# Expert weights in two transfers a piece, and an earlier copy of the first piece's value weights

## The chip, the core and the metric

The kernel runs on one core of a Trainium2 chip. The metric is the device time of one execution in microseconds (us), the median of several runs. Engines: TensorE (PE) multiplies matrices, VectorE (DVE) and ScalarE (ACT) do elementwise work, GpSimd (POOL) a few small steps and the indirect gathers, and SyncE (SP) issues most transfers (DMA) from HBM to the on-chip memory. The transfers run on 16 DMA engines.

## What is computed

Two layers of a decoder trunk on 256 tokens of width 1024. Each layer adds to the residual stream h a mix of three head groups, a cross attention, and a feed-forward part. Layer 0 has a dense feed-forward part; layer 1, which matters here, has eight experts of inner width 2816 of which each token uses two:

```python
def swiglu(x, w_up, w_down):
    g, v = jnp.split(x @ w_up, 2, axis=-1)
    return (jax.nn.silu(g) * v) @ w_down

logits = x2 @ w_router
top_val, top_idx = lax.top_k(logits, 2)
gate = softmax(top_val)
# for each expert e: rows of the tokens that chose it
y = swiglu(x_rows, w_up[e], w_down[e]) * gate_of_row
# h += sum over a token's two experts of y
```

All weights are float32. The experts' weights are 277 MB, every one of which is read once.

## The kernel before, in words

Everything up to layer 1's cross attention runs first, in about the first 600 us. Then the router decides, and for each expert up to 80 (CAP) token rows are gathered by matrix products with a one-hot matrix (`gather`, L2588; `gather_half` at L1827 takes each half out of PSUM into `xg`).

An expert's weights are cut into 22 pieces (HT), each of 128 inner columns. A piece is 128 partitions x 3072 float32 values: 1024 gate values, 1024 value values, 1024 down values, so 12 KB in each partition. The pieces live in 13 places: eleven in `ring`, one in `extra`, and one, piece 20 (PARTED), in three unrelated tensors (`sqx`, `bcl`, `memT`). Pieces 0 to 8 and 9 to 17 of an expert share nine places (CYCLE = 9); 18, 19, 20, 21 have one each. `place(t)` and `part(t, n)` say where a piece and its third n (0 gate, 1 value, 2 down) are.

For each piece, DVE copies the gate third to a fixed place (`stage_gate`, L1838) and the value third (`stage_value`, L1842), and ACT the down third (`stage_down`, L1011). PE reads only the staged copies (`up_gate`, `up_value`, L2613 and L2616, line L2609 in the profile; `down`, L2619, line L2626). Between the up and the down products ACT takes a tanh (L1018) and DVE does two steps (L1886, L1891). PE's order is: gate and value of piece 0, then for each t gate of t, down of t-1, value of t.

Each place has a semaphore in `moe_full`, which a landed transfer raises by 16; `expert_in` (L458) waits for it to reach the count of the turn before any copy is made. IN_TWO names the pieces 1 and 3, whose first filling comes in two transfers.

SP issues all weight transfers in one order. The first 13 pieces are loaded before the router, as places come free in the earlier stages (`first`, L566). After that `refill` (L552) goes through the pieces: it waits until both the value third and the down third of the piece that lay in the place have been copied (`value_staged`, `down_staged`), then issues one transfer of the whole piece through `fill`, or three for piece 20. `rows_out` writes an expert's output rows to HBM, between refills. POOL reads them back at the end (L1133 to L1141), into places that the last pieces have left; it waits for the semaphores of pieces 20 and 21 too.

On DVE, ahead of the experts' loop, stand these steps in this order (L1846 to L1853): the choice of expert 0's rows (`choose`), the gate copy of piece 0, the tokens' gates (L1789 to L1793), both gather halves (L1830), the value copy of piece 0 (L1844), the table of positions (L1795) and the test for overflow (L1804). `xg_ready` is signalled at the end of the second gather half; PE's first expert product waits for it.

Of the kernel before, what the change touches and what calls it, by code (L numbers as in the profile page):

```python
# [36 lines left out]
FF, E, TOPK = 2816, 8, 2  # L37
HT = FF // P
# [18 lines left out]
HS_ORDER = [4, 5, 6, 7, 2, 3, 8, 9, 0, 1, 10]  # L57
NHS, HSW = len(HS_ORDER), (UPW + DNW) // 2
CYCLE, PARTED, AHEAD = 9, 20, 3
IN_TWO = (1, 3)  # L60
RING = 6
DB = D // P

# [198 lines left out]
def trunk(nc, x, mem, w_in, w_small, w_x, w_out, t5_table, ffn_w, router, moe_w, par_cols, s5_lam, s5_bc,  # L262
          consts, t5_hot, bias_rows, y_rows, out):
    with ExitStack() as ctx:
        sem = Sems(nc, ctx)
# [1 line left out]
        plan_banks(banks)  # L267
        slot_full = [sem[f"slot{s}_full"] for s in range(SLOTS)]
        slot_free = [sem[f"slot{s}_free"] for s in range(SLOTS)]
        moe_full = [sem[f"moe{s}_full"] for s in range(NHS + 2)]  # L270

        def sb(name, shape, dt=F32):
            return ctx.enter_context(nc.sbuf_tensor(name, shape, dt))
# [11 lines left out]
        hs = ring[:].rearrange("p s n -> p (s n)").rearrange("p (s n) -> p s n", n=HSW)  # L285
# [159 lines left out]
        def place(t):  # L445
            t %= HT
            if t < 2 * CYCLE:
                return HS_ORDER[t % CYCLE]
            return {18: HS_ORDER[9], 19: NHS, PARTED: NHS + 1, 21: HS_ORDER[10]}[t]

        def part(t, n):
            if t == PARTED:
                return parted[n]
            if place(t) == NHS:
                return extra[:, 1024 * n:1024 * n + 1024]
            return hs[:, place(t), 1024 * n:1024 * n + 1024]

        def expert_in(eng, turn, t):  # L458
            full = moe_full[place(t)]
            if t == HT:  # L460
                eng.wait_ge(full, turn * 32 + 48)
            elif t < 2 * CYCLE:
                eng.wait_ge(full, turn * 32 + 16 * (t // CYCLE + 1 + (t % CYCLE in IN_TWO)))
            elif t == PARTED:
                eng.wait_ge(full, turn * 48 + 48)
            else:
                eng.wait_ge(full, turn * 16 + 16)

# [32 lines left out]
        def _(sp):  # L501
# [40 lines left out]
                    for c in range(CH):  # L542
                        item(f"ff{c}", ffn_w[c])

            def fill(t, piece):
                if t == PARTED:
                    for n in range(3):
                        sp.dma_start(part(t, n), piece[:, 1024 * n:1024 * n + 1024]).then_inc(moe_full[place(t)], 16)  # L548
                else:
                    sp.dma_start(extra[:] if place(t) == NHS else hs[:, place(t)], piece).then_inc(moe_full[place(t)], 16)  # L550

            def refill(turn, e, ts):  # L552
                for t in ts:
                    n = t - 12 if t < CYCLE else t - 8 if t < 2 * CYCLE else t - 21
                    sp.wait_ge(sem["value_staged"], turn * HT + n)
                    sp.wait_ge(sem["down_staged"], turn * HT + n)
                    fill(t, moe_w[bass.ds(e, 1), t].rearrange("o p n -> p (o n)") if not isinstance(e, int) else moe_w[e, t])

            def rows_out(e):
                for g in range(2):  # L560
# [3 lines left out]
                  .then_inc(sem["y_written"], 16)  # L564

            def first(t, n0=0, n1=3):  # L566
                if t == PARTED:
                    for n in range(n0, n1):
                        sp.dma_start(part(t, n), moe_w[0, t][:, 1024 * n:1024 * n + 1024]).then_inc(moe_full[place(t)], 16)
                else:  # L570
                    slot = extra if place(t) == NHS else hs[:, place(t)]
                    sp.dma_start(slot[:, 1024 * n0:1024 * n1], moe_w[0, t][:, 1024 * n0:1024 * n1]).then_inc(moe_full[place(t)], 16)

            last = L - 1
            first(19)
# [62 lines left out]
        def _(act):  # L638
# [370 lines left out]
            act.activation(ex, lg, ACT.Exp).then_inc(sem["r_exp"], 1)  # L1009

            def stage_down(turn, t):  # L1011
                expert_in(act, turn, t)
                act.activation(st_down, part(t, 2), ACT.Copy).then_inc(sem["down_staged"], 1)  # L1013

            def expert(turn, at, s, last=False):
# [34 lines left out]
        def _(pool):  # L1050
# [79 lines left out]

            pool.wait_ge(sem["rows_known"], 1)
            pool.wait_ge(sem["y_written"], 16 * (E - 1) + 1)
            for r, (slot, count) in enumerate(((place(PARTED), 48 * E), (place(HT - 1), 16 * E))):  # L1133
                pool.wait_ge(moe_full[slot], count)
                for i in range(NT):
                    pool.wait_ge(sem["value_staged"], (E - 1) * HT + CYCLE + 1 + 2 * r + i)
                    pool.wait_ge(sem["down_staged"], (E - 1) * HT + CYCLE + 1 + 2 * r + i)
                    pool.indirect_dma_start(  # L1138
                        out=returned[r][i], out_offset=None, in_=y_rows.rearrange("e c d -> (e c) d"),
                        in_offset=bass.IndirectOffsetOnAxis(ap=row_of[:, 2 * r + i:2 * r + i + 1], axis=0))\  # L1140
                        .then_inc(sem[f"y_returned{2 * r + i}"], 16)  # L1141
# [3 lines left out]
        def _(dve):  # L1145
# [690 lines left out]
            GATES_AT, PICK_AT = 2, 8  # L1836

            def stage_gate(turn, t):  # L1838
                expert_in(dve, turn, t)
                dve.tensor_copy(st_gate, part(t, 0)).then_inc(sem["gate_staged"], 1)  # L1840

            def stage_value(turn, t):  # L1842
                expert_in(dve, turn, t)
                dve.tensor_copy(st_value, part(t, 1)).then_inc(sem["value_staged"], 1)  # L1844

            choose(lambda i: pos[:, i, 0:1])  # L1846
            stage_gate(0, 0)
            gates_of_tokens()
            for g in range(2):
                gather_half("", g)  # L1850
            stage_value(0, 0)
            fill_table()
            overflow()  # L1853

            def rows_of_ranks():
# [911 lines left out]
```

## Time and profile before

| | us |
|---|---|
| median of 3 runs | 1253.61 (1252.09 to 1255.91) |
| the profiled execution | 1255.73 |
| its span, first to last instruction | 1253.8 |
| PE busy in it | 1224.1 (98%) |
| DVE busy | 706.9 (56%) |
| ACT busy | 423.4 (34%) |
| mean transfer rate over the span | 288 GB/s |
| largest transfers | 158 of 1536 KB to `ring`, 8 to `extra`, 3 x 8 of 512 KB to the parts of piece 20 |

How to read it: the profile is of one execution, taken on the chip. Times of single rows are from the span's start. PE's busy time is of pipelined instructions and says little on how near PE is to its limit. "DMA" is the mean busy share of the 16 DMA engines, and "GB/s" what they moved. A wait is ended by a releaser; what matters is the releaser that comes last on the chain that ends last. A "packet" of the DMA view is one row of a transfer (one partition's stretch), or one of the 16 tiny ones that report a transfer's end.

### The profile page before, as it was taken

What the parts mean: (1) busy time and instruction counts of PE and PEld (TensorE: products, weight loads), DVE (VectorE), ACT (ScalarE), POOL (GpSimd) and SP (SyncE); (2) the same over time, 40 slices, a digit from 0 to 9 for tenths busy, and PEclk for the clock granted to TensorE, in tenths of its full rate; (3) what the DMA queues carried; (4) which work ended last, traced back from release to release, by engine and by line L of the source; (5) the groups of instructions that cost most, each with busy time, mean ns of one, the idle gap of its engine ahead of it and who ended that gap; (6) DMA issues with size and microseconds to landing.
All of it is one profiled execution on the core that took longest, in us unless ns stands there. A gap on an engine that the chain in (4) does not pass through costs nothing.

```text
span 1253.8 us, 48989 instructions
## 1 busy us (share of the span) xinstructions
PE 1224.1 (98%) x21590; PEld 1042.5 (83%) x21590; DVE 706.9 (56%) x1639; ACT 423.4 (34%) x877; POOL 100.7 (8%) x161
## 2 busy tenths in 40 slices
PE   7999999999999999999999999999999999999997
PEld 5755567788877775557799999999999999999986
DVE  6876536557866376644555555545455554554545
ACT  5516423001002142733233333333333334333332
POOL 1270110000000055011000000000000000000001
PEclk9999999999999999999999999999999999999999
DMA  9521025253451543515799999999999999999995
GB/s 373 223 93 68 1 101 217 101 202 135 168 196 74 218 188 139 206 52 193 295 418 426 424 426 425 426 427 424 426 427 427 424 427 424 427 427 424 427 423 195
DMA packets 36571, 360.97 MB, mean 288 GB/s; under 512 B 4163, under 2 KB 5827, under 8 KB 11548
## 3 DMA queue, kind: packets, MB, share of 16 engines
q1 hardware_dynamic: 33776, 354.86, 68.6%
q10 hardware_dynamic: 2156, 3.19, 0.7%
q0 software_dynamic: 576, 2.10, 0.5%
q8 instruction: 37, 0.61, 0.2%
q14 instruction: 26, 0.21, 0.0%
HBM read 356.77 MB, written 3.36 MB: 287 GB/s over the span
## 4 chain that ended last, share of the span: by engine, by line
PE 80%; DMA 9%; DVE 2%; SPq 1%; ACT 1%; issue 0%; POOL 0%; DVEq 0%; ACTq 0%
PE bank L2609 25%; PE bank L1951 18%; PE bank L2626 12%; DMA ring<-moe_w_dram 9%; PE bank L2554 6%; PE bank L2323 4%; PE bank L2311 2%; PE bank L1959 2%; PE bank L2595 2%; PE bank L2252 1%; PE bank L2340 1%; SPq L548 1%; PE bank L2645 1%; PE bank L2132 1%; PE bank L2059 0%
## 5 line engine op out<-in xcount | busy, mean ns | idle before, releaser
L2609 PE MATMUL bank<-R,ring 128*64 128x80 f32 x11264 | 427.3, 233 | 7.6 <-DVE ring L1840 5.5
L2609 PEld LDWEIGHTS bank<-R,ring 128*64 128x64 f32 x11264 | 404.6, 137 | 15.4 <-DVE ring L1840 13.0
L1951 PE MATMUL bank<-ring 128*128 128x128 f32 (+2 forms) x1760 | 284.5, 321 | 1.6 <-ACT ring L668 0.9
L1951 PEld LDWEIGHTS bank<-ring 128*128 128x128 f32 x1760 | 239.9, 191 | 49.1 <-issue 36.6
L2626 PE MATMUL bank<-zz,ring 128*64 128x80 f32 x5632 | 224.7, 233 | 0.0
L1013 ACT ACTIVATE ring<-ring 128x1024 f32<-128x1024 f32 x160 | 169.1, 1057 | 134.4 <-PE bank L2626 134.4
L2626 PEld LDWEIGHTS bank<-zz,ring 128*64 128x64 f32 x5632 | 207.9, 137 | 0.0
L1891 DVE SCALAR_TENSOR_TENSOR zz<-zz,bank 128x80 f32<-128x80 f32 x176 | 41.9, 238 | 162.8 <-PE bank L2609 161.7
L1840 DVE COPY ring<-ring 128x1024 f32<-128x1024 f32 x160 | 110.0, 688 | 27.7 <-DMA ring<-moe_w_dram 27.4
L1018 ACT ACTIVATE sqx<-bank 128x80 f32<-128x80 f32 x176 | 41.7, 237 | 222.4 <-PE bank L2609 221.8
L1844 DVE COPY ring<-ring 128x1024 f32<-128x1024 f32 x160 | 109.8, 686 | 0.2 <-DVE R L1830 0.2
L1886 DVE SCALAR_TENSOR_TENSOR zz<-sqx,bank 128x80 f32<-128x80 f32 x176 | 41.8, 238 | 91.8 <-ACT sqx L1018 91.1
L2554 PE MATMUL bank<-ring,zz 128*128 128x512 f32 x176 | 79.0, 592 | 0.0
L2554 PEld LDWEIGHTS bank<-ring,zz 128*128 128x128 f32 x176 | 31.8, 190 | 32.0 <-issue 31.8
L2323 PE MATMUL bank<-ring 128*128 128x512 f32 x128 | 56.1, 594 | 0.0
L1138 POOL DMA_INDIRECT ring<-y_rows_dram,row_of x4 | 4.7, 1185 | 628.3 <-ACT ring L1013 627.3
L2323 PEld LDWEIGHTS bank<-ring 128*128 128x128 f32 x128 | 23.8, 190 | 27.8 <-issue 27.7
L1005 ACT ACTIVATE sqx<-xn 128x256 f32<-128x256 f32 x22 | 9.2, 416 | 90.3 <-DVE xn L1687 90.3
L1001 ACT ACTIVATE xn<-bank 128x128 f32<-128x128 f32 x22 | 6.1, 275 | 80.0 <-PE bank L1951 80.0
L2311 PE MATMUL bank<-ring,R 128*128 128x256 f32 (+1 forms) x96 | 31.7, 459 | 0.0
L705 ACT ACTIVATE ring<-ring,nmx 128x128 f32<-128x128 f32 (+1 forms) x64 | 28.3, 445 | 8.6 <-DVE nmx L1572 8.1
L1062 POOL TENSOR_TENSOR rs<-rs,cst 128x1 f32<-128x1 f32 (+4 forms) x34 | 30.5, 897 | 2.8
(352 smaller groups left out, 1118.0 us busy)
## 6 DMA issues: line engine op xcount, KB each, us to landing
ring<-moe_w_dram SPq DMA_DIRECT2D x158, 1536.0 KB, 22.3
ring<-ffn_w_dram SPq DMA_DIRECT2D x11, 3072.0 KB, 10.1
ring<-w_in_dram SPq DMA_DIRECT2D x6, 2048.0 KB, 7.2
extra<-moe_w_dram SPq DMA_DIRECT2D x8, 1536.0 KB, 23.7
ring<-w_out_dram SPq DMA_DIRECT2D x4, 2048.0 KB, 8.1
ring<-w_small_dram SPq DMA_DIRECT2D x2, 3072.0 KB, 10.2
ring<-w_x_dram SPq DMA_DIRECT2D x2, 3072.0 KB, 11.0
ring<-w_in_dram SPq DMA_DIRECT2D x2, 2144.0 KB, 15.1
```

The source lines that it names most:

```text
L1013: act.activation(st_down, part(t, 2), ACT.Copy).then_inc(sem["down_staged"], 1)
L1018: act.activation(eth, pb[0][:, 0:CAP], ACT.Tanh, scale=0.5).then_inc(sem["e_tanh"], 1)
L1840: dve.tensor_copy(st_gate, part(t, 0)).then_inc(sem["gate_staged"], 1)
L1844: dve.tensor_copy(st_value, part(t, 1)).then_inc(sem["value_staged"], 1)
L1886: dve.scalar_tensor_tensor(es[t % 2], eth, 1.0, pb[0][:, 0:CAP], ALU.add, ALU.mult).then_inc(sem["e_half"], 1)
L1891: dve.scalar_tensor_tensor(eT, es[t % 2], 0.5, pb[1][:, 0:CAP], ALU.mult, ALU.mult).then_inc(sem["e_gated"], 1)
L1951: i = pe.matmul(out_ap, a, b, start=(k == 0), stop=(k == n - 1))
L2311: e = pe.matmul(ps(nm)[:, 0:c1 - c0], memg[:, k, P * i:P * i + P], wkv[:, k, c0:c1], start=(k == 0), stop=(k == KT - 1))
L2323: e = pe.matmul(ps(nm)[:], xT[:, k, P * i:P * i + P], w[:, k], start=(k == 0), stop=(k == KT - 1))
L2554: e = pe.matmul(pb[4 + g][:], hT[:, t % 2, P * (g // 2):P * (g // 2) + P], w[:, mt, 512 * (g % 2):512 * (g % 2) + 512], start=(t == 0), st ...
L2609: e = pe.matmul(pb[out_bank][c0:c0 + 64, 0:CAP], half[:, P * k + c0:P * k + c0 + 64], xg[:, k], start=(k == 0), stop=(k == KT - 1), tile_p ...
L2626: e = pe.matmul(o[c0:c0 + 64], st_down[:, P * b + c0:P * b + c0 + 64], eT, start=False, stop=last, tile_position=(0, c0), skip_group_check ...
```

## The change

The semaphore of a place becomes two, one for the gate and value thirds and one for the down third. A refill becomes two transfers, each with its own wait: gate and value (8 KB in each partition) once the old value third has been copied, and down (4 KB) once the old down third has been copied. For piece 20 it stays three transfers, the first two on one semaphore. In the first filling each third comes as a transfer of its own. DVE's copies wait for the first semaphore and ACT's for the second. POOL's waits at the end are for the down semaphores. On DVE, the value copy of piece 0 moves up to stand right behind its gate copy, and the table is filled between the two gather halves.

```diff
-        moe_full = [sem[f"moe{s}_full"] for s in range(NHS + 2)]
+        part_full = [[sem[f"moe{s}_{part}_full"] for part in ("up", "down")] for s in range(NHS + 2)]
...
-        def expert_in(eng, turn, t):
-            full = moe_full[place(t)]
+        def expert_in(eng, turn, t, n):
+            full, in_two = part_full[place(t)][n], 16 * (n == 0)
             if t == HT:
-                eng.wait_ge(full, turn * 32 + 48)
+                eng.wait_ge(full, turn * 32 + 48 + in_two)
             elif t < 2 * CYCLE:
-                eng.wait_ge(full, turn * 32 + 16 * (t // CYCLE + 1 + (t % CYCLE in IN_TWO)))
-            elif t == PARTED:
-                eng.wait_ge(full, turn * 48 + 48)
+                eng.wait_ge(full, turn * 32 + 16 * (t // CYCLE + 1) + in_two)
+            elif t == PARTED and n == 0:
+                eng.wait_ge(full, turn * 32 + 32)
+            elif n == 0:
+                eng.wait_ge(full, turn * 16 + 16 + in_two)
             else:
                 eng.wait_ge(full, turn * 16 + 16)
...
             def refill(turn, e, ts):
                 for t in ts:
                     n = t - 12 if t < CYCLE else t - 8 if t < 2 * CYCLE else t - 21
+                    piece = moe_w[bass.ds(e, 1), t].rearrange("o p n -> p (o n)") if not isinstance(e, int) else moe_w[e, t]
+                    full = part_full[place(t)]
                     sp.wait_ge(sem["value_staged"], turn * HT + n)
+                    if t == PARTED:
+                        for m in range(2):
+                            sp.dma_start(part(t, m), piece[:, 1024 * m:1024 * m + 1024]).then_inc(full[0], 16)
+                    else:
+                        slot = extra if place(t) == NHS else hs[:, place(t)]
+                        sp.dma_start(slot[:, 0:2048], piece[:, 0:2048]).then_inc(full[0], 16)
                     sp.wait_ge(sem["down_staged"], turn * HT + n)
-                    fill(t, moe_w[bass.ds(e, 1), t].rearrange("o p n -> p (o n)") if not isinstance(e, int) else moe_w[e, t])
+                    sp.dma_start(part(t, 2), piece[:, 2048:3072]).then_inc(full[1], 16)
...
             def first(t, n0=0, n1=3):
...
+                for n in range(n0, n1):
+                    sp.dma_start(part(t, n), moe_w[0, t][:, 1024 * n:1024 * n + 1024]).then_inc(part_full[place(t)][n // 2], 16)
...
-            for r, (slot, count) in enumerate(((place(PARTED), 48 * E), (place(HT - 1), 16 * E))):
-                pool.wait_ge(moe_full[slot], count)
+            for r, t in enumerate((PARTED, HT - 1)):
+                pool.wait_ge(part_full[place(t)][1], 16 * E)
...
             choose(lambda i: pos[:, i, 0:1])
             stage_gate(0, 0)
+            stage_value(0, 0)
             gates_of_tokens()
-            for g in range(2):
-                gather_half("", g)
-            stage_value(0, 0)
+            gather_half("", 0)
             fill_table()
+            gather_half("", 1)
             overflow()
```

## Rows read from the trace of the kernel before

**Rows 1.** The page: DMA share in tenths and GB/s, 40 slices of the span

```profile
DMA  9521025253451543515799999999999999999995
GB/s 373 223 93 68 1 101 217 101 202 135 168 196 74 218 188 139 206 52 193 295 418 426 424 426 425 426 427 424 426 427 427 424 427 424 427 427 424 427 423 195
```

**Rows 2.** Windows: stretch, length, each engine's busy time, then clock, DMA share, GB/s

```profile
650.00:1225.00 575.00, 569.29 (x16054) 561.19 (x16052) 294.94 (x713) 216.11 (x338) 0.00 (x0) 1.00 1.01 426
1200.00:1228.00 28.00, 25.52 (x698) 24.34 (x692) 12.71 (x29) 9.80 (x15) 0.00 (x0) 1.00 1.01 423
```

**Rows 3.** The chain of waits in expert 0: start, length, what

```profile
644.58 2.21 PE bank L2609 x64
646.79 1.11 PE bank L2626 x32
```

**Rows 4.** The chain of waits at the end of the span

```profile
1176.25 58.69 DMA ring<-moe_w_dram x2
...
1234.96 0.70 DVE ring L1840
```

**Rows 5.** Windows: the last weights

```profile
1230.00:1234.00 4.00, 3.77 (x110) 3.61 (x106) 1.88 (x5) 1.29 (x2) 1.61 (x1) 1.00 0.07 29
```

**Rows 6.** The page, DMA issues: tensor, count, KB each, median us from issue to landing

```profile
ring<-moe_w_dram SPq DMA_DIRECT2D x158, 1536.0 KB, 22.3
```

**Rows 7.** DMA view, packets of 800:840, 510:512, 1140:1142 and 1058:1060

```profile
DMA packets 1561, 17.07 MB, mean 427 GB/s; under 512 B 172, under 2 KB 172, under 8 KB 172
...
DMA packets 117, 0.84 MB, mean 422 GB/s; under 512 B 14, under 2 KB 14, under 8 KB 14
...
DMA packets 215, 0.83 MB, mean 414 GB/s; under 512 B 23, under 2 KB 23, under 8 KB 210
...
DMA packets 211, 0.81 MB, mean 404 GB/s; under 512 B 22, under 2 KB 22, under 8 KB 207
```

**Rows 8.** Windows: the first refills

```profile
614.00:625.00 11.00, 9.67 (x258) 9.09 (x256) 6.36 (x18) 1.99 (x5) 0.00 (x0) 0.98 0.54 193
```

**Rows 9.** Timeline of SP's queue: start, length, line, what; refills 1, 2, 3

```profile
616.34 0.35 SPq L550 DMA_DIRECT2D ring<-moe_w_dram  x1
...
622.76 0.34 SPq L550 DMA_DIRECT2D ring<-moe_w_dram  x1
...
626.06 0.33 SPq L550 DMA_DIRECT2D ring<-moe_w_dram  x1
```

**Rows 10.** Timeline of DVE and ACT around expert 0's start; brackets: idle before

```profile
608.83 1.04 ACT L1013 ACTIVATE ring<-ring 128x1024 f32<-128x1024 f32 x1
...
610.45 0.69 DVE L1840 COPY ring<-ring 128x1024 f32<-128x1024 f32 x1
...
612.95 0.49 DVE L1830 TENSOR_TENSOR R<-bank,par 128x320 f32<-128x320 f32 x1 [1.11 <-PE bank L2595]
614.81 0.49 DVE L1830 TENSOR_TENSOR R<-bank,par 128x320 f32<-128x320 f32 x1 [1.37 <-PE bank L2595]
615.46 0.69 DVE L1844 COPY ring<-ring 128x1024 f32<-128x1024 f32 x1 [0.16 <-DVE R L1830]
...
618.01 0.24 DVE L1886 SCALAR_TENSOR_TENSOR zz<-sqx,bank 128x80 f32<-128x80 f32 x1 [0.62 <-DVE flag L1806]
...
618.91 0.69 DVE L1844 COPY ring<-ring 128x1024 f32<-128x1024 f32 x1
...
621.48 1.06 ACT L1013 ACTIVATE ring<-ring 128x1024 f32<-128x1024 f32 x1 [0.96 <-PE bank L2626]
```

**Rows 11.** Timeline of POOL and DVE in the tail

```profile
1232.24 1.61 POOL L1138 DMA_INDIRECT ring<-y_rows_dram,row_of  x1 [627.34 <-ACT ring L1013]
...
1237.68 1.29 DVE L1878 SCALAR_TENSOR_TENSOR h<-ring,R,h 128x1024 f32<-128x1024 f32 x1 [1.15 <-DMA ring<-y_rows_dram,row_of]
```

**Rows 12.** Timeline of SP's queue: the longest issue

```profile
1193.96 9.61 SPq L548 DMA_DIRECT2D memT<-moe_w_dram  x1
```

**Rows 13.** Transfers to one tensor of piece 20, all of the span

```profile
DMA to landing us min/median/max: 4.5/22.0/31.8
```

More of the change, by code:

```diff
@@ L59 @@
 CYCLE, PARTED, AHEAD = 9, 20, 3
-IN_TWO = (1, 3)
 RING = 6
@@ L543, in _ @@
                         item(f"ff{c}", ffn_w[c])
[L545 to L550, printed above, removed]
             def refill(turn, e, ts):
@@ L566, in first @@
             def first(t, n0=0, n1=3):
[L567 to L572, printed above, removed]
+                for n in range(n0, n1):
+                    sp.dma_start(part(t, n), moe_w[0, t][:, 1024 * n:1024 * n + 1024]).then_inc(part_full[place(t)][n // 2], 16)
             last = L - 1
@@ L1011, in stage_down @@
             def stage_down(turn, t):
-                expert_in(act, turn, t)
+                expert_in(act, turn, t, 1)
                 act.activation(st_down, part(t, 2), ACT.Copy).then_inc(sem["down_staged"], 1)
@@ L1838, in stage_gate @@
             def stage_gate(turn, t):
-                expert_in(dve, turn, t)
+                expert_in(dve, turn, t, 0)
                 dve.tensor_copy(st_gate, part(t, 0)).then_inc(sem["gate_staged"], 1)
             def stage_value(turn, t):
-                expert_in(dve, turn, t)
+                expert_in(dve, turn, t, 0)
                 dve.tensor_copy(st_value, part(t, 1)).then_inc(sem["value_staged"], 1)
```

## The prediction

> **What bounds the kernel now.** I read the page's forty slices first. From about 625 us on every slice moves 424 to 427 GB/s and the DMA row stands at 9 [rows 1]; there the experts run, and there most of the time goes. The windows say it sharper: over 650 to 1225 us the mean DMA share is 1.01 at 426 GB/s, while PE is "busy" too [rows 2]. So two resources look full, and the pace of each has to be compared. PE's chain in the early experts is 2.21 us of gate and value products and 1.11 us of down products, 3.32 us a piece [rows 3]. A piece is 128 rows of 12 KB, 1.573 MB, and at 426 GB/s lasts 3.69 us. PE is faster by 0.37 us a piece, and lives on the pieces loaded ahead; when those are used up the transfers set the pace. The chain of waits ends that way: 58.69 us of weight transfers in a row, then at 1234.96 the gate copy (L1840) of the last piece [rows 4]. From that copy to the span's end at 1253.8 are 18.8 us of tail. So the end is set by (a) when the stream of refills becomes continuous, (b) how long each piece occupies the stream, (c) how long after the last landing the tail runs. In (a) to (c) I cost the change.
>
> One refinement: the stream is done at about 1228, yet from 1230 to 1234 there are still 29 GB/s [rows 5], which is about 426/16: one of the 16 DMA engines is some 5 us behind, and the last piece is whole only when it is through. It works through the same rows as the others, so an addition per row reaches it fully.
>
> **(b) The seam inside a piece: the cost.** Today a refill is one transfer of 12 KB rows (158 of them go to the ring [rows 6]). The change makes it one of 8 KB rows and one of 4 KB rows. The bytes stay; the rows double. The trace shows all three sizes with the engines full, and with the counts I get the time of one row on one engine:
> - 12 KB: 800 to 840 us, 1561 packets of which 172 are the tiny ones at the ends of transfers, so 1389 rows; 40 us x 16 engines / 1389 = 0.4608 us [rows 7].
> - 8 KB: 510 to 512 us (the early value-and-down transfer of pieces 1 and 3), 117 - 14 = 103 rows; 32 / 103 = 0.3107 us [rows 7].
> - 4 KB: 1140 to 1142 us (piece 20, which already comes as three transfers), 215 - 23 = 192, of which 210 - 23 = 187 are 4 KB and 5 are 12 KB; (32 - 5 x 0.461) / 187 = 0.1588 us. 1058 to 1060 us: 185 of 4 KB and 4 of 12 KB, 0.1630 us [rows 7].
> 8 KB and 4 KB are 0.4695 us against 0.4608: 8.7 ns more a row, and with 8 rows per engine and piece 70 ns a piece. With 0.1630 it is 12.9 ns and 103 ns. For the low end I let the plain row be as slow as the slowest stretch, 423 GB/s in place of 427 [rows 2, 7]: 0.465, then 4.6 ns and 37 ns. I take 70: the 8.7 ns rest on the fuller of the two 4 KB stretches, and a seam much dearer than that would show as a far lower rate at 4 KB.
> How many pieces pay: 8 experts x 22 = 176 pieces, 13 are loaded ahead, 163 are refilled. Seven of these are piece 20, whose three transfers stay three. The first three refills I work out in (a). That leaves 153 pieces x 70 ns = +10.7 us (5.7 to 15.8). No stretch of the stream hides it, as the stream has no gap after 650 us. The pieces loaded ahead now come in three transfers, at most 17 ns a row more (0.14 us a piece); the DMA engines have idle slices there [rows 1], and the last of them is counted in (a) as nothing.
>
> The Trainium skill, page "DMA: Bandwidth & Descriptors", section "Rules for kernel authors", speaks against the change more strongly: it wants at least 1 MiB in a DMA, and the down part is half of that. Its section "Anatomy of one DMA" has a fixed cost of about 2.0 us beside bytes/436e3; exposed once a piece, by an estimate from that page, this would be some 306 us over 153 pieces. The trace has 512 KB transfers back to back at 404 to 414 GB/s [rows 7], so that cost is overlapped here.
>
> **(a) The stream starts earlier: the gain.** Between 614 and 625 us the DMA share is 0.54: 5.1 us of idle engines [rows 8]. These are the first refills. Refill 1 is issued at 616.34, refill 2 at 622.76, refill 3 at 626.06 [rows 9]; from there issues come every 3.3 us, faster than 3.69, and the queue never empties again.
> What held them. Refill 1 waits for the value copy of piece 0 (L1844 at 615.46), which stands behind both gather halves (L1830 at 612.95 and 614.81) although its gate copy ran at 610.45 [rows 10]. Moved to right behind the gate copy it runs at 611.1 to 611.8. The 0.69 us push the gate arithmetic from about 611.83 to 612.5, before the gather half at 612.95 can start: covered, with 0.4 us to spare. The table (0.9 us before, [rows 10] between L1844 and L1886) goes into the gap 613.44 to 614.81: covered, with 0.4 us. The down copy of piece 0 ran at 608.83. So refill 1 is issued at 612.0, and follows piece 21 without a gap.
> PE starts with the second gather half as before, but DVE is free sooner: before, it came to L1886 only at 618.01, held by value copy, table and overflow test; ACT's tanh is there at about 617.15. Then L1886 at 617.2, gate copy 1 0.8 us sooner, of which PE's start of piece 1 keeps 0.6 to 0.7 (it has the zero products to do).
> Refill 2 waited for both copies of piece 1: value at 618.91 to 619.60, down at 621.48 to 622.54 [rows 10]. Now 8 KB rows go when the value copy is done, 619.60 - 0.7 = 618.9; issued 619.05, data (0.8 us later, as refill 1 shows data from 617 on) 619.9 to 622.4. Down rows: copy done 621.85, issued 622.0, data 622.8 to 624.1. Refill 3: 8 KB part issued 622.9, data 624.1 to 626.6; down part issued 625.3, data 626.6 to 627.9. Before: refill 2 has data 623.6 to 627.3 and refill 3 to 631.0. The stream is ahead by 3.1 us, of which 0.7 come from the moved copy. SP takes the waits in order, so the down wait of a piece stands ahead of the next piece's first part; it costs nothing once there is a queue. Bounds: 0.7 if splitting brings nothing, 5.1 if all idle time goes.
> Because PE goes faster than the stream, everything it gains beyond this is lost at the next wait for data.
>
> **(c) The tail.** The gate copy of the last piece waits for 8 KB rows alone. They land 8 x 0.159 = 1.27 us before the down rows, which ACT needs only 3.2 us after. Piece 20's first wait also drops its third transfer. But DVE in the tail also waits for returned rows: POOL issues the first gather at 1232.24 behind piece 20's down part as before, and DVE adds it at 1237.68 [rows 11], ahead of L1886 of piece 21. That order is kept and does not move, so I take half: -0.6 us (0 to -1.3).
>
> **Sum.** -3.1 + 10.7 - 0.6 = +7.0 us. The profiled execution took 1255.73 us, 1.9 more than its span, and would take 1262.7; it lies 2.1 above the median 1253.61. For the median I say 1253.61 + 7.0 = 1260.6 us, slower by 0.56%.
>
> **Rivals.**
> - *The early refill does not come about* (SP's waits in order, or PE's start not moved): gain 0.7 for 3.1. 1253.6 + 10.7 - 0.7 - 0.6 = 1263.0. Against: the two copies are 2.9 us apart in [rows 10]. 0.10.
> - *A cheap seam with a full start gain*: 37 ns a piece and 4 us of start: 5.7 - 4 - 0.6 = +1.1, 1254.7. For: both are inside the bounds above. Against: both must come together. 0.17.
> - *Faster*: the 4 KB rows of a piece follow its 8 KB rows at no cost in a full queue (the 8 KB rows were counted in another stage), and the seam is free; then -3.1 - 0.6 = -3.7, 1249.9. It decides below 3.7 / 153 = 24 ns a piece. Against: piece 20 is in the full stream and is slower per byte. 0.09.
> - *The queue holds transfers, not bytes*: at 1193.96 one issue took 9.61 us [rows 12]; the next, at 1203.66, was used at 1234.96 [rows 4], so 31.3 / 3.69 = 8.5 pieces were outstanding. If it is their number that is limited, twice as many transfers leave half of that work in the queue, 16 us. If an issue then stays blocked longer than the queue lasts, the stream tears: each time some us; it decides from blocks of about 16 us on, and the longest seen is 9.61. With five tears of 2 us: 1270. 0.02.
> - *Fixed cost exposed*: the quickest 512 KB transfer to a part of piece 20 lands 4.5 us after its issue [rows 13], 1.27 of it data. If the other 3.2 us stood in the stream once a piece: 153 x 3.2 = 490, about 1750 us. Against: the 404 to 414 GB/s of [rows 7]. 0.01. (It is the mechanism that the skill's page above has in mind.)
>
> **How the numbers follow.** Forecast 0.61, the rivals 0.10, 0.17, 0.09, 0.02, 0.01. A measurement of this kernel can tell about 0.3%, 3.8 us, from no change. Slower by more: 0.61 + 0.10 + 0.02 + 0.01 = 0.74; within: 0.17; faster: 0.09. The range takes the low cost with the full start gain below, 5.7 - 5.1 - 0.6 = 0.0, and the high cost with the other terms as forecast above, 15.8 - 3.1 - 0.6 = +12.1: 1253.6 to 1265.7. Outside lie the faster case, the last two, and a little of the others.
>
> **What would show it.** The stretch 614 to 625 with a DMA share near 0.75 and a first refill issued at 612; 8 KB and 4 KB transfers in the experts at 417 to 420 GB/s where it was 426; the last gate copy about 7.6 us later less 1.3, at 1241; the tail at 19.5 us. Wrong would be the seam if the experts still move 426 GB/s; wrong would be the start if refill 3 has landed no sooner; and the whole view would be wrong if the last gate copy waits for PE and not for its transfer.

## The result, and the profile after

The changed kernel takes 1263.66 us, median of 4 runs (1261.38 to 1264.5), beside 1253.04 for the kernel before (4 runs, 1252.09 to 1255.91). The ratio is 1.008 [1.0065, 1.0095]: 10.6 us slower, where 7.0 was forecast. The profiled execution took 1261.38 us, its span is 1259.6. All ratios are of undisturbed executions: one of few_splits, below, took 4491 us, and the intervals leave it out.

The page of the kernel after: DMA share and GB/s in 40 slices, then packets, then the refills (count, KB each, median us to landing).

```profile
DMA  9521025254352534425999999999999999999995
GB/s 373 228 84 68 1 101 216 101 201 154 148 200 91 222 159 167 175 76 203 341 419 417 418 419 416 419 418 417 417 419 418 416 419 418 416 419 418 418 416 217
...
DMA packets 62204, 360.99 MB, mean 287 GB/s; under 512 B 7011, under 2 KB 8675, under 8 KB 38716
...
ring<-moe_w_dram SPq DMA_DIRECT2D x149, 1024.0 KB, 20.8
ring<-moe_w_dram SPq DMA_DIRECT2D x182, 512.0 KB, 19.2
```

Two things are to be seen against [rows 1, 6]. The slice in which the experts begin moves 341 GB/s where it moved 295: the stream is up sooner. And from 658 us on the slices stand at 416 to 419 where they stood at 423 to 427: there the stream gives it back, in 18 slices alike. The bytes of the whole kernel are the same.

Windows of the kernel after: the gather, the first refills, the experts, the last transfers (stretch, length, busy time of PE, weight load, DVE, ACT, POOL, then clock, DMA share, GB/s).

```profile
611.00:614.00 3.00, 2.03 (x60) 1.87 (x54) 2.73 (x12) 0.00 (x0) 0.00 (x0) 1.00 1.01 408
614.00:625.00 11.00, 10.56 (x292) 10.21 (x294) 5.59 (x15) 2.83 (x5) 0.00 (x0) 1.00 0.94 350
650.00:1225.00 575.00, 566.06 (x15910) 556.75 (x15908) 292.38 (x707) 214.26 (x335) 0.00 (x0) 1.00 1.02 418
1200.00:1228.00 28.00, 25.71 (x701) 24.47 (x696) 12.46 (x29) 10.00 (x15) 0.00 (x0) 1.00 1.02 417
1230.00:1234.00 4.00, 3.06 (x88) 2.90 (x86) 1.64 (x4) 1.06 (x1) 0.00 (x0) 1.00 1.03 417
```

The DMA share over 614 to 625 rose from 0.54 [rows 8] to 0.94, against 0.75 forecast (0.82 in after_again); the engines are as "full" as before (1.02 against 1.01 in [rows 2]) and yet move less, which is what more rows of the same bytes look like. At 1230 to 1234, where [rows 5] had 29 GB/s, the stream still runs.

The queue of SP at the first refills (start, length, line; L557 is the gate-and-value part, L559 the down part):

```profile
611.84 0.36 SPq L557 DMA_DIRECT2D ring<-moe_w_dram  x1
612.38 0.34 SPq L559 DMA_DIRECT2D ring<-moe_w_dram  x1
618.00 0.33 SPq L557 DMA_DIRECT2D ring<-moe_w_dram  x1
620.97 0.33 SPq L559 DMA_DIRECT2D ring<-moe_w_dram  x1
621.84 0.33 SPq L557 DMA_DIRECT2D ring<-moe_w_dram  x1
624.19 0.33 SPq L559 DMA_DIRECT2D ring<-moe_w_dram  x1
```

Against [rows 9], the first refill went out 4.5 us sooner (forecast 612.0), the second 4.8 us for its larger part (forecast 619.05), the third 4.2 us (forecast 622.9). Not all of this is the change. The gather of expert 0 on PE ran at 2.4 GHz here (granted clock 1.00 over 611 to 614 us) and took 2.44 us; in the kernel before it had 0.50, that is 1.2 GHz, and took 4.08 us. In after_again, a second profile of the changed kernel, it took 4.08 us too, and the three issues are at 613.02, 620.22 and 624.06.

The chain that ended last, at the end of the span:

```profile
1213.57 4.17 SPq L554
...
1217.79 1.83 SPq L559
...
1219.66 20.59 DMA ring<-moe_w_dram
...
1240.28 0.71 DVE ring L1838
...
1244.57 1.11 PE bank L2593 x32
1245.68 0.11 issue
1245.78 1.33 PE bank L2624 x32
...
1253.65 0.69 DVE h L1923
```

It ends as in [rows 4]: transfers, then the gate copy of the last piece (L1838), at 1240.28 where 1241 was forecast. From it to the copy of the output rows are 13.4 us, nearly all PE, and 19.3 us to the span's end (18.8 before, 19.5 forecast). The one new element, SP blocked in issues of 4.17 and 1.83 us, holds up no data: the stretch around it moves 417 GB/s.

### The profile page after: what moved, and what is told of

It is laid out like the page before. It is cut to its first block, busy times and chain, and to the rows that moved or that the text cites. A ratio compares the mean times of both kernels' runs of the same rounds, so it can differ in the third digit from the quotient of the medians.

```text
span 1259.6 us, 49250 instructions
## 1 busy us (share of the span) xinstructions
PE 1223.9 (97%) x21590; PEld 1040.9 (83%) x21590; DVE 706.4 (56%) x1639; ACT 423.8 (34%) x877; POOL 99.7 (8%) x161
## 4 chain that ended last, share of the span: by engine, by line
PE 70%; DMA 10%; SPq 9%; DVE 2%; issue 1%; ACT 0%; POOL 0%; DVEq 0%; ACTq 0%
PE bank L2607 19%; PE bank L1949 18%; DMA ring<-moe_w_dram 10%; PE bank L2624 9%; PE bank L2552 6%; PE bank L2321 4%; SPq L559 4%; SPq L557 3%; PE bank L2309 2%; PE bank L1957 2%; PE bank L2250 1%; PE bank L2338 1%; PE bank L2593 1%; SPq L554 1%; PE bank L2130 1%
## 5 line engine op out<-in xcount | busy, mean ns | idle before, releaser
L1949 PE MATMUL bank<-ring 128*128 128x128 f32 (+2 forms) x1760 | 284.5, 321 | 1.5 <-ACT ring L666 0.9
L1949 PEld LDWEIGHTS bank<-ring 128*128 128x128 f32 x1760 | 239.9, 191 | 49.1 <-issue 36.6
L1838 DVE COPY ring<-ring 128x1024 f32<-128x1024 f32 x160 | 110.2, 688 | 39.5 <-DMA ring<-moe_w_dram 39.4
L1684 DVE TENSOR_TENSOR xn<-bank,xn 128x256 f32<-128x256 f32 x22 | 9.3, 425 | 37.9 <-PE bank L1949 37.7
## 6 DMA issues: line engine op xcount, KB each, us to landing
ring<-w_x_dram SPq DMA_DIRECT2D x2, 3072.0 KB, 10.7
```

The lines of the kernel that those rows point to most:

```text
L1949: i = pe.matmul(out_ap, a, b, start=(k == 0), stop=(k == n - 1))
```

## The experiments

The theory: one more row boundary per partition and piece slows the stream by some 70 ns a piece, and that, less an earlier start of the stream, is the loss. Its rivals: the cost belongs to the transfers (issue, queue, semaphore) and not to the rows; the early refill or the moved copy did not work; the time was lost in the tail. Each ratio is formed against runs of the kernel before in the same rounds, so it can differ a little from the quotient of two medians.

### The two kernels once more

The noise had to be known first: the profiled execution before (1255.73) lay 2.7 us above the median of 1253.04, the one after 2.3 below its own.

> The changed kernel as it is, for the comparisons of this set. Theory A (the seam inside a piece costs some 70 ns in a stream of transfers that has no gap): the median again some 10 us above the kernel before, experts at 418 GB/s. Theory B (the loss is mostly a chance of the first measurement, beyond the 7.0 us that were forecast): about 7 us above it.

> The kernel before as it is, for a second profile of it. The first profiled execution (span 1253.8, 1255.73 us) lay 3 us above the median of its runs. Theory: the start of the experts, the lag of the slowest DMA engine or the tail differ from execution to execution, and a median one has its last gate copy 1 to 3 us ahead of 1235 us. If the second profile shows the last gate copy at 1235 again, the rest of the loss (2.6 us beyond the forecast) lies in the change.

Measured: after_again 1262.19 us (6 runs), ratio 1.0072 [1.0057, 1.0086], profiled 1262.35. before_again 1253.39 (12 runs), 1.0003 [0.9991, 1.0015], profiled 1253.35. Here both profiled executions are at their medians, so this pair is the better one to take apart. The gate copy of the last piece, from the timelines of before_again and of after_again:

```profile
1233.03 0.69 DVE L1840 COPY ring<-ring 128x1024 f32<-128x1024 f32 x1 [1.04 <-DMA ring<-moe_w_dram]
```

```profile
1242.08 0.70 DVE L1838 COPY ring<-ring 128x1024 f32<-128x1024 f32 x1 [1.11 <-DMA ring<-moe_w_dram]
```

The loss is complete at this line: 9.05 us, the spans differ by 9.1 (1251.4 and 1260.5). Behind the line next to nothing is added.

### One part alone

order_only is the kernel before with the moved value copy and nothing else:

```diff
             stage_gate(0, 0)
+            stage_value(0, 0)
             gates_of_tokens()
-            for g in range(2):
-                gather_half("", g)
-            stage_value(0, 0)
+            gather_half("", 0)
             fill_table()
+            gather_half("", 1)
             overflow()
```

split_only is the changed kernel with exactly this taken back. split_late keeps both, but SP waits for both copies ahead of either part, so that a piece goes in two transfers with nothing refilled early:

```diff
                     sp.wait_ge(sem["value_staged"], turn * HT + n)
+                    sp.wait_ge(sem["down_staged"], turn * HT + n)
...
-                    sp.wait_ge(sem["down_staged"], turn * HT + n)
                     sp.dma_start(part(t, 2), piece[:, 2048:3072]).then_inc(full[1], 16)
```

> The kernel before with only the new order on DVE ahead of the experts' loop: value copy of piece 0 right behind its gate copy, table between the gather halves. Transfers as before, one of 12 KB rows a piece. Theory A: the stream of refills is what sets the end, and it starts some 0.7 us sooner, so -0.7 us (0 to -1.8); rate in the experts stays at 426 GB/s. If the order itself were what costs, it would be slower than before by several us.

> The changed kernel with the old order on DVE: only the transfers are split. Theory A: the loss stays and is 0.7 us larger than in the full change, some +8 to +11 us on the kernel before; 418 GB/s in the experts; first refill issued at about 616 us again.

> The changed kernel, but SP waits for the value copy and the down copy before it issues either of a piece's two transfers. So the seam stays and the early refill goes. Theory A with my price of the early refill: 2.4 us slower than the full change. If the early refill never came about, or is given back later, no difference from the full change.

Measured: order_only 1253.35 us (12 runs), 1.0003 [0.9992, 1.0014]; split_only 1267.92 (4 runs), 1.0128 [1.0109, 1.0148]; split_late 1265.97 (4 runs), 1.0107 [1.0091, 1.0123].

The two stretches of the windows view, for order_only, split_only and split_late in turn:

```profile
614.00:625.00 11.00, 10.19 (x274) 9.68 (x272) 5.25 (x15) 2.54 (x5) 0.00 (x0) 0.98 0.54 203
650.00:1225.00 575.00, 570.30 (x16102) 562.67 (x16100) 295.03 (x714) 216.28 (x339) 0.00 (x0) 1.00 1.01 425
```

```profile
614.00:625.00 11.00, 9.68 (x241) 9.09 (x239) 6.00 (x18) 1.77 (x4) 0.00 (x0) 0.93 0.73 284
650.00:1225.00 575.00, 565.93 (x15910) 556.72 (x15908) 292.26 (x707) 213.74 (x335) 0.00 (x0) 1.00 1.02 418
```

```profile
614.00:625.00 11.00, 9.44 (x258) 9.03 (x260) 4.92 (x13) 2.60 (x5) 0.00 (x0) 1.00 0.39 142
650.00:1225.00 575.00, 565.49 (x15868) 555.51 (x15866) 291.41 (x705) 213.30 (x333) 0.00 (x0) 1.00 1.02 418
```

The lower rate comes with the split and only with it: 418 in both kernels that have it, 425 in the one that hasn't. The early refill works: without it (split_late) the stretch 614 to 625 moves 142 GB/s, with it 350 and 307 (after, after_again), and the kernel is 1265.97 - 1262.19 = 3.8 us slower, where 2.4 were expected. So the rival in which the early refill does not come about falls. The moved copy alone changes nothing that these runs can tell (0.7 us was forecast for it, and the interval reaches from -1.0 to +1.8 us).

split_only is 5.7 us slower than after_again, too much for a copy that is 0.7 us long. Its chain of waits shows why; the timeline of DVE at the last piece (brackets: idle time before, and what ended it):

```profile
1243.56 0.72 DVE L1838 COPY ring<-ring 128x1024 f32<-128x1024 f32 x1 [1.07 <-DMA ring<-moe_w_dram]
1248.16 0.24 DVE L1889 SCALAR_TENSOR_TENSOR zz<-zz,bank 128x80 f32<-128x80 f32 x1 [3.88 <-issue]
```

For 3.88 us DVE waits for nothing that the profile shows, between two instructions of which the second follows at once elsewhere. Of the 5.0 us between the profiled executions of split_only and after_again (1267.37 and 1262.35) 3.9 are this. The weights have all but landed by then. What the DMA engines do from 1244 to 1248.2 us are the rows that POOL reads back (q0), and two packets of an instruction queue (q14):

```profile
q0 software_dynamic: 323, 1.20, 86.5%
q14 instruction: 2, 0.02, 1.2%
q1 hardware_dynamic: 2, 0.00, 0.2%
```

The stall comes back below.

### How the cost grows, and with what

three_transfers is the changed kernel with gate and value apart too, three transfers of 4 KB rows a piece:

```diff
-                    if t == PARTED:
-                        for m in range(2):
-                            sp.dma_start(part(t, m), piece[:, 1024 * m:1024 * m + 1024]).then_inc(full[0], 16)
-                    else:
-                        slot = extra if place(t) == NHS else hs[:, place(t)]
-                        sp.dma_start(slot[:, 0:2048], piece[:, 0:2048]).then_inc(full[0], 16)
+                    for m in range(2):
+                        sp.dma_start(part(t, m), piece[:, 1024 * m:1024 * m + 1024]).then_inc(full[0], 16)
```

small_rows is the kernel before, one transfer a piece and one semaphore, with the weights laid out in HBM so that a partition's 12 KB stand in three places of 4 KB:

```diff
-            moe_w_down[0].reshape(E, HT, P, D)], axis=3),
+            moe_w_down[0].reshape(E, HT, P, D)], axis=3).reshape(E, HT, P, 3, 1024).transpose(0, 1, 3, 2, 4),
...
-                    sp.dma_start(extra[:] if place(t) == NHS else hs[:, place(t)], piece).then_inc(moe_full[place(t)], 16)
+                    slot = extra[:] if place(t) == NHS else hs[:, place(t)]
+                    sp.dma_start(slot.rearrange("p (m n) -> p m n", m=3), piece).then_inc(moe_full[place(t)], 16)
```

If rows cost, both lose the same; if transfers cost, small_rows is as fast as before.

> The changed kernel with gate and value as two transfers in every refill: three transfers of 4 KB rows a piece, 24 rows per DMA engine where the change has 16. Theory A (70 ns a seam and piece, nothing hides it): 154 pieces x 0.07 = +10.8 us on the changed kernel, about +20 us on the kernel before, and some 411 GB/s in the experts. If the loss of the change came from its waits or from the order of the refills, about as slow as the changed kernel.

> The kernel before with the weights laid out in HBM so that gate, value and down of a piece lie apart: each refill is still one transfer with one semaphore and its old wait, but of 4 KB rows, 24 per DMA engine where it had 8. Theory A1 (the price is per row): 156 pieces x 2 x 0.07 = +22 us on the kernel before, as slow as three transfers or more, 411 GB/s. Theory A2 (the price is per transfer: its end report and the start of the next): no change, 426 GB/s.

Measured: three_transfers 1274.46 us (4 runs), 1.0167 [1.0141, 1.0193]; small_rows 1276.42 (4 runs), 1.0191 [1.0162, 1.0221]. The DMA view of 800 to 840 us, for after, three_transfers and small_rows in turn:

```profile
DMA packets 3034, 16.71 MB, mean 418 GB/s; under 512 B 336, under 2 KB 336, under 8 KB 1652
```

```profile
DMA packets 4497, 16.38 MB, mean 410 GB/s; under 512 B 498, under 2 KB 498, under 8 KB 4497
```

```profile
DMA packets 4175, 16.38 MB, mean 410 GB/s; under 512 B 175, under 2 KB 175, under 8 KB 4175
```

small_rows has a third of the tiny packets that stand at the ends of transfers (175 for 498) and the same 16.38 MB. So a row costs, and a transfer does not, once the queue is full. Against the 17.07 MB of [rows 7] one seam a piece takes 0.36 MB from 40 us, and two take 0.69: it is linear.

The DMA view over all of 650 to 1225 gives it finely: 244.69 MB before, 240.16 after, 235.77 in three_transfers, 235.74 in small_rows. By 1.573 MB that is a piece in 3.696, 3.766, 3.836 and 3.837 us: 70 ns for the first seam, 70 for the second.

### Few seams, most of the gain

If the seam costs 70 ns and is worth having only where the queue is short, the change can be made for three refills at the start and for the last piece. few_splits is order_only with this on SP, and with additional waits on DVE ahead of pieces 9, 10, 11 and the last:

```diff
+            for t in EARLY:
+                fill_in_two(0, 0, t, t - 8, f"early{t}")
...
-            refill(E - 1, E - 1, ONCE)
+            refill(E - 1, E - 1, (18, 19, 20))
+            fill_in_two(E - 1, E - 1, 21, 0, "last_up")
...
+            def stage_up_in(turn, t):
+                if isinstance(turn, int) and turn == E - 1 and t == HT - 1:
+                    dve.wait_ge(sem["last_up"], 16)
+                else:
+                    expert_in(dve, turn, t, True)
```

> The kernel before with the new order on DVE, and only four pieces in two transfers: the first three refills (where the DMA engines had 5 us of idle time) and the last piece of all. All other pieces stay one transfer of 12 KB rows. Theory A: the start gain of 3.1 us and up to 0.6 in the tail for 4 x 0.07 us of seams, -3.4 us on the kernel before (0 to -5), 426 GB/s in the experts. If the early refills are worth nothing in themselves, no difference.

> A profile of the kernel with four pieces in two transfers and all others in one, which came out 4 us slower than before where 3.4 us faster were expected. If the theory of the seam holds, the experts move 426 GB/s and the stretch 614 to 625 has less idle time than before; then the loss stands outside the stream, as a stall that no semaphore ends (the engine waits for its instructions) or in the tail. If the stream itself is torn or slower, the theory of the seam misses something.

Measured: few_splits 1256.76 us (13 runs), 1.0031 [1.0015, 1.0047]. few_splits_look is the same kernel, profiled in an execution of 1256.59 us, beside a median of 1253.18 before. The expected gain did not come: it is some 4 us slower than before, where 3.4 us faster were expected. Windows and, below, DVE's timeline of few_splits_look near the end:

```profile
614.00:625.00 11.00, 9.20 (x250) 8.62 (x248) 5.38 (x16) 1.59 (x4) 0.00 (x0) 1.00 0.69 261
650.00:1225.00 575.00, 570.63 (x16123) 563.27 (x16120) 295.86 (x715) 216.56 (x340) 0.00 (x0) 1.00 1.01 426
```

```profile
1229.12 0.24 DVE L1911 SCALAR_TENSOR_TENSOR zz<-sqx,bank 128x80 f32<-128x80 f32 x1 [4.77 <-issue]
```

The rate is back at 426. But near the end DVE stands for 4.77 us, again with nothing that the profile shows to wait for. None of the other profiles so far has such a stall; this kernel and split_only do. Two experiments put the question whether it is the code of DVE.

few_splits_on_act gives DVE the program of order_only. Now the down part has the semaphore of its own, and ACT, which copies it, waits for that:

```diff
-        def expert_in(eng, turn, t, up=False):
+        def expert_in(eng, turn, t, down=False):
             full = moe_full[place(t)]
-            if up and t in EARLY:
+            if down and t in EARLY:
                 eng.wait_ge(sem[f"early{t}"], 16)
+            if down and t == HT - 1 and isinstance(turn, int) and turn == E - 1:
+                eng.wait_ge(sem["last_down"], 16)
```

order_and_waits is order_only with six waits an expert on DVE that have always been met, and no split at all:

```diff
+            def stage_up_in(turn, t):
+                if t in (9, 10, 11):
+                    dve.wait_ge(sem["selected"], 1)
                 expert_in(dve, turn, t)
```

> Again only the first three refills and the last piece in two transfers, but the extra wait of those pieces stands on ACT (for the down part); DVE's instructions are those of the kernel with the new order alone. Theory C (in few_splits the 4 us were a DVE that waited for its own instructions, 4.8 us at 1225 us, as six more waits shifted its code): no such stall on DVE, the early start stays, and the median is 3 us below the kernel before (0 to -5). If the stall was chance or comes from SP's longer program, again about 4 us slower than before.

> The kernel with the new order alone, plus the six waits per expert on DVE that few_splits had, here on a semaphore that was raised long ago; no transfer is changed. Theory C: the code after them lies elsewhere, DVE waits for instructions near the end as in few_splits (3 to 5 us that no semaphore ends), and the median is 2 to 5 us above the kernel with the order alone. If the waits are harmless: no difference.

Measured: few_splits_on_act 1252.41 us (12 runs), 0.9992 [0.998, 1.0004]; order_and_waits 1255.57 (12 runs), 1.0023 [1.001, 1.0036]. In order_and_waits, from DVE's timeline:

```profile
1226.41 0.24 DVE L1891 SCALAR_TENSOR_TENSOR zz<-sqx,bank 128x80 f32<-128x80 f32 x1 [4.84 <-issue]
```

and the DMA view of 1222 to 1228, its queues:

```profile
q1 hardware_dynamic: 335, 2.22, 89.8%
q14 instruction: 1, 0.01, 0.3%
```

Six waits that cost nothing to meet brought the stall, in a kernel with neither a split nor a new transfer; 2.2 us separate its median from order_only's. In the window stands one packet of an instruction queue, beside a weight stream that has the engines nearly full (89.8%). The reading that fits: the waits shift the code behind them, DVE comes to the end of the code it has loaded, and the fetch of more takes its turn behind the other transfers. The Trainium skill, page "Runtime: NRT & Kernel Launch", section "Instruction fetch mechanics", has each engine's code refilled in blocks by a DMA queue of the engine's own and calls the crossing "mostly hidden"; if the stalls of 3.9 to 4.8 us in three kernels are such crossings, they are not hidden here. This reading is argued, not shown. That the packet belongs to DVE, and that it is late because of the other transfers, was not tried; order_only has eight packets of q14 between 1200 and 1250 us and no stall. And the place of the code can't be the whole of it: split_only has a stall with the same steps on DVE as the changed kernel, only in another order ahead of the experts' loop, and the changed kernel has none.

few_splits_on_act loses only 0.76 us that way (ahead of its last gate copy). Its windows, and the last gate copy:

```profile
614.00:625.00 11.00, 10.91 (x302) 10.56 (x304) 5.36 (x14) 2.98 (x6) 0.00 (x0) 1.00 0.92 345
650.00:1225.00 575.00, 570.53 (x16120) 563.17 (x16118) 295.76 (x715) 216.52 (x340) 0.00 (x0) 1.00 1.01 426
```

```profile
1229.99 0.90 DVE L1861 COPY ring<-ring 128x1024 f32<-128x1024 f32 x1 [0.76 <-issue]
```

It comes 3.0 us ahead of before_again's. But this execution, 1249.21 us, is the fastest of its twelve, and it had the gather of expert 0 at 2.4 GHz (2.44 us); few_splits_look had the router's last products and the gather at 1.2 GHz for the most part (granted clock 0.50 over 608 to 611, 0.53 over 611 to 614). Counted from the span's start, few_splits_on_act had moved 112.55 MB by 650 us and few_splits_look 110.96, with the same transfers: 3.7 us at 426 GB/s. So of the 7.4 us between the two executions half is the start, and most of the rest is the stall (3.96 us on the chain, for 0.76). By medians few_splits_on_act is 1.4 us under the before of its rounds, where 3 were expected, an effect that its interval does not part from none. It is the best version found, 4.4 us better than few_splits by medians; it is not shown to beat the kernel before.

### The additions in the tail

DVE waits for returned rows in the tail of the changed kernel too, and longer than the 1.15 us of [rows 11]. POOL and DVE of after:

```profile
1238.74 1.21 POOL L1136 DMA_INDIRECT ring<-y_rows_dram,row_of  x1 [633.92 <-DVE ring L1842]
...
1243.81 1.28 DVE L1876 SCALAR_TENSOR_TENSOR h<-ring,R,h 128x1024 f32<-128x1024 f32 x1 [2.02 <-DMA ring<-y_rows_dram,row_of]
```

later_returns moves two of the four additions behind the work of the last piece, to see whether this wait is worth something:

```diff
-            ROWS_AT, RETURN_AT = (1, 3, 5), (20, 21)
+            ROWS_AT, RETURN_AT = (1, 3, 5), (21,)
...
                 if s == "L":
-                    add_returned(1, 0)
+                    add_returned(0, 1)
...
                 if s == "L":
+                    add_returned(1, 0)
                     gather_half("n", 1, turn, last=True)
```

> The changed kernel with the first two additions of returned rows on DVE moved behind the last piece's steps (piece 21 and the yT1 copy). Theory: in the changed kernel DVE waits some 2 us for the first returned rows ahead of L1884 of the last piece, and that eats the 1.27 us by which the last gate copy can run earlier; from the last gate copy to the span's end 17.8 us where the changed kernel has 18.4 to 19.3, and a median 0.6 us lower (0 to -1.5). If the tail is PE's own chain, no difference.

Measured: 1263.91 us (4 runs), 1.0085 [1.0062, 1.0107]. No gain; its profile has a tail of 20.5 us. The wait is gone, and DVE is late elsewhere; from the chain of waits of later_returns:

```profile
1250.73 0.51 issue
1251.24 1.28 DVE h L1876
...
1252.96 1.29 DVE h L1876
```

The additions now stand on the chain, behind the last products. How much they had held before can be read from the chain of after, above: 0.11 us of "issue" at 1245.68, and down products of 1.33 us behind it where the kernel before has 1.11, 0.33 us together (0.11 in after_again). In later_returns neither is there, and no more than that was gained ahead of the output rows. So the returned rows took 0.1 to 0.3 us of the tail, and my theory that they eat the 1.27 us falls.

## Why the prediction came out as it did, point by point

- **What bounds the kernel**: as read. In both kernels, in both executions of each, the last gate copy waits for its transfer, and it never waits for PE there. In few_splits_look and order_and_waits the chain to the end goes through their stall and the PE products behind it, and in few_splits_on_act through its 0.76 us.
- **(b) The seam, 70 ns a piece, +10.7 us**: 70 ns measured, 3.766 against 3.696 us, and again 70 for a second seam. Over 650 to 1225 alone 4.53 MB less at 418 GB/s are 10.8 us, and some 11.0 with the stretch up to the end of the stream. It belongs to the rows, not to the transfers. The estimate by the Trainium skill's page "DMA: Bandwidth & Descriptors" with an exposed fixed cost (some 306 us) is excluded: half-megabyte transfers queue without a gap, at 410 GB/s in three_transfers.
- **(a) The stream starts earlier, -3.1 us**: the mechanism is there, and the size was met by one execution and missed by the other. What counts is what has been moved by 650 us from the span's start. The DMA view of 0 to 650 us for before, after, before_again and after_again in turn:

```profile
DMA packets 10351, 111.21 MB, mean 171 GB/s; under 512 B 1203, under 2 KB 2867, under 8 KB 4316
DMA packets 14875, 112.72 MB, mean 173 GB/s; under 512 B 1707, under 2 KB 3371, under 8 KB 10218
DMA packets 10370, 111.44 MB, mean 171 GB/s; under 512 B 1203, under 2 KB 2867, under 8 KB 4316
DMA packets 14758, 111.92 MB, mean 172 GB/s; under 512 B 1699, under 2 KB 3363, under 8 KB 10188
```

  That is 1.51 MB or 3.6 us at 418 GB/s in the first pair, and 0.48 MB or 1.1 us in the second. Two things that the prediction did not reckon with are in these numbers. First, after_again stood 1.2 us behind after long before the experts (the 80 products of L1949 start at 427.04 and 425.89), so its issues (613.02, 620.22, 624.06) are the forecast ones (612.0, 619.05, 622.9) with this delay. Second, the faster clock of the gather in after is luck: order_and_waits had it too, order_only did not, with the same transfers, and by 650 us they had moved 112.06 and 111.54 MB, 1.2 us apart. With the gather at 2.4 GHz in both, few_splits_on_act is 0.49 MB (1.2 us) and after 0.66 MB (1.6 us) ahead of order_and_waits; that is the early refill without the clock, where 2.4 us were forecast. By medians it is worth 3.8 (split_late). Which of the two sizes holds is open: split_late had moved 111.29 MB by 650 us, as much as the kernel before, but with the clock at 0.50 over 608 to 611 us, and of unprofiled executions the clock of this stretch is not known.
- **(c) The tail, -0.6 us**: the first half held. In few_splits_on_act, which splits only the first refills and the last piece, the bytes moved by 1225 (357.22 MB) were 1.02 MB or 2.4 us ahead of order_only (356.20) and the gate copy 2.8 us, and with the 0.76 us of its stall up to 3.6; so 0.4 to 1.2 us come from waiting for 8 KB rows alone, against 1.27. The other half, that DVE's wait for returned rows eats half of it, was too much: from gate copy to output rows are 13.0 us in before and before_again and 13.4 and 13.2 in after and after_again. So the term, with 1.27 for its first half, was worth -1.2 to -0.9.
- **The sum**: +7.0 forecast, +9.6 and +10.6 measured by medians. On the two profiles of each kernel the mean span differs by 7.45 us: the first profile of before was slow for its kernel and that of after fast. For the pair at its medians, before_again and after_again, the terms are -1.1 for (a), +11.0 for (b), -1.1 for (c), together +8.8, and the spans differ by 9.1. So against the forecast 2.0 us are the oversized start, 0.3 the seam, the tail gives back 0.5, and 0.3 us remain. In the first pair the terms are -3.6, +11.0 and -0.9, together +6.5, and the spans differ by 5.8. The term that fell short in the median pair is the start, then, not the seam. What remains, 0.3 one way and 0.7 the other, is no more than the lag of the slowest DMA engine [rows 5] moves by itself: before and before_again are 0.21 MB (0.5 us) apart by 1225 us and 1.9 us apart at the gate copy.
- **The range**, 1253.6 to 1265.7, holds 1263.66; its width was needed, for the bounds of the seam (5.7 to 15.8), which were wider than the seam proved to be, covered instead the 3 us that the terms did not. That it held is in part luck. The rivals: early refill absent (1263.0) is the nearest in number and is excluded by its mechanism; the cheap seam and the free seam fall with the 70 ns, the tears and the exposed fixed cost with the even 418 GB/s. SP was blocked in issues, as the rival of the full queue has it, but for 5.09 us at the most and in the chain above for 4.17 us, while the transfer issued behind it took 20.6 us to land.

## What to carry to other kernels

Where a stream of large transfers sets the pace, count rows per partition before transfers: a second row cost the stream 1.9% (3.766 for 3.696 us), however few transfers it came in. If a transfer is to be split at all, split it where the queue behind it is short (the first refills, the last piece); here even that was not shown to beat the kernel before. And when an edit that should be free costs 2 to 5 us, look in the chain for "issue" of that length: in two kernels with six more waits an engine stood so, and a kernel with such waits and nothing else tells their part from that of the edit. A start read off one profiled execution can hold one or two microseconds of clock: compare the granted clock of the same products on both sides first.

## What had not been expected of the hardware

- Stalls of DVE of 3.88, 4.77 and 4.84 us in "issue", two late in the weight stream and one just behind it, in one kernel with no other change than the new order and six waits that were always met; order_only had none, order_and_waits 4.84 us, and the ratio went from 1.0003 to 1.0023.
- The granted clock of the gather is a matter of the execution. The same products (L2595 before, L2593 after) over 611 to 614 us had a granted clock of 0.50, that is 1.2 GHz, with PE busy all 3.00 us before, while after's row above has 1.00, 2.4 GHz, with PE busy 2.03 us; after_again had 0.67. The start of expert 0 on PE, 614.44 in after and 616.66 in after_again, differs by 2.2 us: 1.2 were there at 427 us already, the other 1.0 goes with the clock of the gather (4.08 us for 2.44). Why the clock differs was not looked into. The window in before:

```profile
611.00:614.00 3.00, 3.00 (x52) 3.00 (x50) 1.23 (x6) 0.00 (x0) 0.00 (x0) 0.50 0.89 366
```

- Two executions of the same kernel had their last weights 1.9 us (before) and 1.8 us (after) apart. A sum of terms of 1 to 10 us, made on one profiled execution, carries this with it.
